# DeltaNet inverse: triangles of two matrices share one matrix, and eight modulation tiles are read in another stage

## The diff under test

A masked triangle of a forward and one of a backward unit, or of two units that are upper and lower, are put side by side in one 128x128 matrix, so that a pair has three batches of two matrices: two packed ones and one of single matrices. Each of the two packed batches has `X` and `T` masked anew in each level (`Xm` by DVE, `Nm` by POOL) with masks `tri` that DVE makes once (`triangles`). In the last level both `X` and `T` are brought up to date for the first batch and taken apart by masks (`last_of`). The modulation tiles added within a pair go from six to four, and those in the slots of the DeltaNet stage from 22 to 30. In a pair the halves stand at other places: two in level 1, one in levels 2, 4 and 6, and three behind the levels. The diff, cut to its core:

```diff
-ADA_PAIR = 6
+ADA_PAIR = 4
 ADA_PAIRS = N_ADA - ADA_PAIR * HEADS // 2
-ADA_AFTER = {W_GATE + ROWS_PAIR // 4 * p + n: many for p in range(HEADS // 2) for n, many in ((2, 1), (3, 2), (4, 2), (5, 1))}
+ADA_AFTER = {W_GATE + ROWS_PAIR // 4 * p + n: 1 for p in range(HEADS // 2) for n in (2, 3, 5, 6)}
 ADA_AFTER.update({W_SWKV + n: 1 + n // 3 for n in range(4)})
 ADA_AFTER.update({W_SWQ + n: 1 for n in (3, 5)})
-ADA_AFTER.update({W_DN + n: 1 + (n % 2 == 0) * (n < 16) for n in range(2, N_REST)})
+ADA_AFTER.update({W_DN + n: 2 for n in range(2, N_REST)})
...
-    batch_n = (4, 3, 3)
+    batch_n = (4, 4, 2)
     amat = [r(f"amat{b}", [P, batch_n[b], P]) for b in range(3)]
-    a_lvl = [r(f"a_lvl{b}", [P, batch_n[b], P]) for b in range(3)]
-    ym_at = mid.where[0] + 2 * size_of([P, sum(batch_n), P])
-    Tm, Xm, Ym = ([mid(f"{n}{b}", [P, batch_n[b], P]) for b in range(3)] for n in ("Tm", "Xm", "Ym"))
+    a_lvl = [r(f"a_lvl{b}", [P, 2, P]) for b in range(2)]
+    tri = r("tri", [P, LEVELS - 1, P])
+    Tm = [mid(f"Tm{b}", [P, 2, P]) for b in range(3)]
+    x_whole = [mid(f"x_whole{b}", [P, 2, P]) for b in range(2)]
+    m_two, x_four, m_one = mid("m_two", [P, 4, P]), mid("x_four", [P, 4, P]), mid("m_one", [P, 2, P])
+    Xm = [m_two[:, 0:2, :], x_four[:, 0:2, :], m_one[:, :, :]]
+    Nm = [m_two[:, 2:4, :], x_four[:, 2:4, :], Tm[2][:, :, :]]
+    ym_at = mid.where[0]
+    Ym = [mid(f"Ym{b}", [P, 2, P]) for b in range(3)]
+    a_lvl.append(mid("a_lvl2", [P, 2, P]))
+    mid.where[0] = max(mid.where[0], ym_at + 2 * SEQ * 4 + 2 * P * 4)
...
     def batch_units(b):
 
-        return [(0, 0), (0, 1), (1, 0), (1, 1)] if b == 0 else [(b - 1, 2 + i) for i in range(3)]
-
-
-    X_BANK, Y_BANK = (4, 5, 3), (2, 1, 0)
+        return [(j, u) for j in range(2) for u in ((2, 3), (0, 1), (4,))[b]]
+
+    def first_of(t, b):
+
+        return t[b][:, :, :] if b == 2 else t[b][:, :, :].rearrange("p (j u) n -> p j u n", u=2)[:, :, 0, :]
+
+    def second_of(t, b):
+
+        return t[b][:, :, :].rearrange("p (j u) n -> p j u n", u=2)[:, :, 1, :]
+
+    GC_BANK, X_BANK, Y_BANK = (2, 4, 5), (2, 4, 5), (1, 3, 0)
...
-            for lvl in range(1, LEVELS):
+            def mask_a(lvl, b):
+
+                if lvl == 1:
+                    pool.wait_ge(t_made, 3 * p + b + 1)
+                if p or lvl > 1:
+                    pool.wait_ge(y_mm, at_level(p, lvl - 1, b))
+                pool.tensor_tensor(a_lvl[b][:, :, :], first_of(amat, b), both(joins[:, lvl, :]), ALU.mult).then_inc(a_masked, 1)
+
+            def mask_t(lvl, b):
+
+                if lvl > 1:
+                    pool.wait_ge(t_upd, at_update(p, lvl - 1, b))
+                pool.tensor_tensor(Nm[b], Tm[b][:, :, :], both(tri[:, lvl - 1, :]), ALU.mult).then_inc(n_masked, 1)
+
+            for b in range(3):
+                mask_a(1, b)
+                if b < 2:
+                    mask_t(1, b)
+            for lvl in range(2, LEVELS):
                 for b in range(3):
-                    if lvl == 1:
-                        pool.wait_ge(t_made, 3 * p + b + 1)
-                    if p or lvl > 1:
-                        pool.wait_ge(y_mm, at_level(p, lvl - 1, b))
-                    pool.tensor_tensor(a_lvl[b][:, :, :], amat[b][:, :, :], joins[:, lvl, :].unsqueeze(1).to_broadcast([P, batch_n[b], P]), ALU.mult).then_inc(a_masked, 1)
+                    mask_a(lvl, b)
+                for b in range(2):
+                    mask_t(lvl, b)
...
-            copy_x(0, 0)
-            copy_x(0, 1)
+                act.activation(Ym[b][:, :, :], y_bank(b), ACT.Copy).then_inc(ym_copied, 1)
+
             gates_to(p, HIGHS_AT["front"])
             for lvl in range(1, LEVELS):
                 copy_y(lvl, 0)
+                if lvl == LEVELS - 1:
+                    copy_whole(0)
                 copy_y(lvl, 1)
+                if lvl == LEVELS - 1:
+                    copy_whole(1)
                 if lvl == 1:
-                    copy_x(0, 2)
+                    copy_x(0)
                 gates_to(p, HIGHS_AT[f"lvl{lvl}"])
                 copy_y(lvl, 2)
-                if lvl < LEVELS - 1:
-                    copy_x(lvl, 0)
-                    copy_x(lvl, 1)
                 if lvl == 4:
                     gate_values(2 * p)
                 if lvl < LEVELS - 1:
-                    copy_x(lvl, 2)
+                    copy_x(lvl)
...
+        def triangles():
+
+            dve.wait_ge(dm_in, 64)
+            dve.wait_ge(le_in, 32)
+            dve.tensor_tensor(joins[:, :, :], joins[:, :, :], dm_raw[:, :, :], ALU.add).then_inc(dm_cast, 1)
+            dve.tensor_copy(dk[:, :, :], dk_raw[:, :, :]).then_inc(dm_cast, 1)
+            side, near_by, pick, odd = amat[0][:, 0, :], amat[0][:, 1, :], amat[0][:, 2, :], amat[0][:, 3, 0:LEVELS]
+            dve.wait_ge(dm_cast, 2)
+            dve.tensor_reduce(odd, dm_raw[:, :, :], axis=AX.X, op=ALU.max)
+            dve.tensor_tensor(side, le[:, 0, :], le[:, 1, :], ALU.subtract)
+            dve.tensor_tensor(keep[:, 3, :], le[:, 3, :], ident[:, :], ALU.subtract)
+            n = stepped(dve.tensor_tensor(near_by, ident[:, :], joins[:, 0, :], ALU.add))
+            dve.wait_ge(own_step, n)
+            dve.tensor_scalar(keep[:, 3, :], keep[:, 3, :], -HUGE, HUGE, ALU.mult, ALU.add)
+            for lvl in range(1, LEVELS):
+                n = stepped(dve.scalar_tensor_tensor(out=pick, in0=side, scalar=odd[:, lvl:lvl + 1], in1=le[:, 1, :], op0=ALU.mult, op1=ALU.add))
+                dve.wait_ge(own_step, n)
+                dve.tensor_tensor(tri[:, lvl - 1, :], pick, near_by, ALU.mult)
+                n = stepped(dve.tensor_tensor(near_by, near_by, joins[:, lvl, :], ALU.add))
+                dve.wait_ge(own_step, n)
+
         normalize(0)
         stream_to(W_GATE + 1)
-        dve.wait_ge(dm_in, 64)
-        dve.tensor_tensor(joins[:, :, :], joins[:, :, :], dm_raw[:, :, :], ALU.add).then_inc(dm_cast, 1)
-        dve.tensor_copy(dk[:, :, :], dk_raw[:, :, :]).then_inc(dm_cast, 1)
+        triangles()
...
         def update_t(p, lvl, b):
 
-            n = batch_n[b]
-            dve.wait_ge(tp_mm, at_update(p, lvl, b))
+            dve.wait_ge(tp_mm, at_turned_t(p, lvl, b))
             if lvl == 1:
                 dve.wait_ge(t_made, 3 * p + b + 1)
             else:
                 dve.wait_ge(t_upd, at_update(p, lvl - 1, b))
-            dve.tensor_tensor(Tm[b][:, :, :], Tm[b][:, :, :], bank[Y_BANK[b]][:, 0:n * P].rearrange("p (u n) -> p u n", n=P), ALU.subtract).then_inc(t_upd, 1)
-
-        def update_x(p, b):
-
-            n = batch_n[b]
+            if b < 2:
+                dve.wait_ge(n_masked, at_packed(p, lvl, b))
+            dve.tensor_tensor(Tm[b][:, :, :], Tm[b][:, :, :], y_bank(b), ALU.subtract).then_inc(t_upd, 1)
+
+        def mask_x(p, lvl, b):
+
+            dve.wait_ge(x_turned, at_level(p, lvl, b))
+            dve.tensor_tensor(Xm[b], x_bank(b), both(tri[:, lvl - 1, :]), ALU.mult).then_inc(m_masked, 1)
+
+        def join_x(p, b):
+
+            dve.wait_ge(x_copied, at_copy(p, LEVELS - 1 + b))
             dve.wait_ge(xp_mm, 3 * p + b + 1)
-            dve.tensor_tensor(Xm[b][:, :, :], Xm[b][:, :, :], bank[X_BANK[b]][:, 0:n * P].rearrange("p (u n) -> p u n", n=P), ALU.subtract).then_inc(x_upd, 1)
+            n = stepped(dve.tensor_tensor(x_whole[b][:, :, :], x_whole[b][:, :, :], x_bank(b), ALU.subtract))
+            dve.wait_ge(own_step, n)
+
+        def last_of(p, b):
+
+            if b == 0:
+                join_x(p, 0)
+                dve.tensor_tensor(x_whole[0][:, :, :], x_whole[0][:, :, :], both(le[:, 2, :]), ALU.mult).then_inc(x_made, 1)
+                dve.wait_ge(tp_mm, (3 * (LEVELS - 2) + 1) * (p + 1))
+                n = stepped(dve.tensor_tensor(Tm[0][:, :, :], Tm[0][:, :, :], y_bank(1), ALU.subtract))
+                dve.wait_ge(own_step, n)
+                dve.tensor_tensor(Tm[0][:, :, :], Tm[0][:, :, :], both(le[:, 2, :]), ALU.mult).then_inc(x_made, 1)
+            elif b == 1:
+                join_x(p, 1)
+                out = x_four[:, :, :].rearrange("p (j d) n -> p j d n", d=2)
+                for d in range(2):
+                    last = dve.tensor_tensor(out[:, :, d, :], x_whole[1][:, :, :], both(le[:, d, :]), ALU.mult)
+                last.then_inc(x_made, 1)
+            else:
+                dve.wait_ge(xp_mm, 3 * p + 3)
+                dve.tensor_tensor(Xm[2], Xm[2], x_bank(2), ALU.subtract).then_inc(x_made, 1)
+
+        next_half = [2 * ADA_PAIRS]
+
+        def halves(many):
+
+            for _ in range(many):
+                ada_half(*divmod(next_half[0], 2))
+                next_half[0] += 1
...
             first_inverse(p, 1)
+            if p == 0:
+                dve.wait_ge(conv_stored[1], 16 * 3 * HEADS // 2)
+            mask_x(p, 1, 0)
             first_inverse(p, 2)
+            mask_x(p, 1, 1)
 
             for lvl in range(1, LEVELS):
                 if lvl == 1:
                     lows_to(p, "front")
```

(119 more changed lines are left out.)

47 lines of the change are left out of this document (27 added, 20 removed).

## The computation

```python
def gated_delta_chunked(q, k, v, g, beta):      # once forwards, once on the reversed sequence
    ...
    decay = jnp.exp(jnp.where(incl, g[..., :, None] - g[..., None, :], -jnp.inf))
    a_kk = jnp.where(strict, jnp.einsum('bhncd,bhnsd->bhncs', k_beta, k) * decay, 0.0)
    t_inv = lax.linalg.triangular_solve(eye + a_kk, jnp.broadcast_to(eye, a_kk.shape),
                                        left_side=True, lower=True, unit_diagonal=True)
    u = jnp.einsum('bhncs,bhnse->bhnce', t_inv, v_beta)
    w = jnp.einsum('bhncs,bhnsd->bhncd', t_inv, k_beta * jnp.exp(g)[..., None])
    ...

def hybrid_layer(x, c, w_ada, ...):
    mod = jnp.dot(jax.nn.silu(c), w_ada) + b_ada            # the modulation
    shift1, scale1, gate1, shift2, scale2, gate2 = jnp.split(mod[:, None, :], 6, axis=-1)
    h = rms_norm(x, norm1_w) * (1.0 + scale1) + shift1
    proj = jnp.dot(h, w_in)
    ...
    x = x + gate1 * jnp.dot(merged, w_out)
    ...
```

## Where the time went without the edit

| | |
|---|---|
| median of 3 runs | 1302.19 us (1298.43 to 1303.35) |
| profiled execution | 1308.02 us, span of the slowest core 1306.2 us |
| spans of the 8 cores | 1250.2 to 1306.2 us |
| PE, PE weight load | 1161.0 us (89%), 967.5 us (74%) |
| DVE, ACT, POOL | 980.6 us (75%), 702.6 us (54%), 189.6 us (15%) |
| moved by DMA | 325.34 MB, mean 249 GB/s |
| chain that ended last | PE 59%, DVE 21%, DMA 10%, ACT 6% |

### Its profile

How to read it: one execution, slowest core, us unless ns; L and a number is a source line. 1 busy time by engine, 2 the same in 40 slices (tenths; PEclk the granted TensorE clock), 3 DMA queues, 4 the chain that set the end, 5 groups by cost and what they waited for, 6 DMA issues and landing times.

```text
span 1306.2 us, 14972 instructions; the slowest of 8 cores (1250.2 to 1306.2 us)
## 1 busy us (share of the span) xinstructions
PE 1161.0 (89%) x5670; PEld 967.5 (74%) x5670; DVE 980.6 (75%) x1261; ACT 702.6 (54%) x1007; POOL 189.6 (15%) x264
## 2 busy tenths in 40 slices
PE   5177789899899988998988989989998999999998
PEld 3166578587788866887877968868876788888886
DVE  1798857778948766676877867858878877877886
ACT  4011143465534557455556555556667766766775
POOL 1000013201212130431613503400000000000000
PEclk9577778889877888899999999988888888888899
DMA  9899867647847679355463552569996999999991
GB/s 282 266 293 285 276 208 261 247 172 242 286 161 276 238 214 342 125 194 197 154 233 134 185 214 104 199 201 329 345 365 207 326 331 336 329 326 337 325 350 68
DMA packets 67975, 325.34 MB, mean 249 GB/s; under 512 B 5728, under 2 KB 13920, under 8 KB 35520
## 3 DMA queue, kind: packets, MB, share of 16 engines
q1 hardware_dynamic: 63936, 311.44, 68.3%
q0 software_dynamic: 3968, 12.95, 3.0%
HBM read 319.12 MB, written 5.24 MB: 248 GB/s over the span
## 4 chain that ended last, share of the span: by engine, by line
PE 59%; DVE 21%; DMA 10%; ACT 6%; issue 3%; SPq 1%; POOL 1%; DVEq 0%; ACTq 0%
PE bank L1577 15%; PE bank L1579 14%; PE bank L1578 14%; DMA raw<-in_adastream_dram 8%; DVE w_lo L1081 7%; DVE front_acc L1134 4%; ACT w_hi L644 3%; PE bank L1885 3%; PE bank L1891 3%; DMA raw<-in_wstream_dram 2%; DVE ada_acc L1055 2%; PE bank L1869 2%; DVE conv L1184 1%; DVE ada_acc L1069 1%; PE bank L1606 1%
## 5 line engine op out<-in xcount | busy, mean ns | idle before, releaser
L1081 DVE TENSOR_TENSOR w_lo<-raw,w_hi 128x1024 fp32r<-128x1024 f32 x270 | 324.2, 1227 | 66.2 <-ACT w_hi L644 65.0
L644 ACT ACTIVATE w_hi<-raw 128x1024 fp32r<-128x1024 f32 x270 | 276.7, 1055 | 77.4 <-PE bank L1579 60.1
L1577 PE MATMUL bank<-w_hi,h_hi 128*128 128x512 f32 x416 | 185.5, 446 | 21.5 <-DVE w_lo L1081 17.7
L1577 PE MATMUL bank<-act_hi,w_hi 128*128 128x512 f32 (+1 forms) x384 | 155.3, 405 | 33.5 <-DVE act_lo L1155 30.6
L1579 PE MATMUL bank<-w_lo,h_hi 128*128 128x512 f32 x416 | 174.6, 420 | 0.0
L1578 PE MATMUL bank<-w_hi,h_lo 128*128 128x512 f32 x416 | 174.4, 419 | 0.0
L1578 PE MATMUL bank<-act_hi,w_lo 128*128 128x512 f32 (+1 forms) x384 | 151.0, 393 | 0.0
L1579 PE MATMUL bank<-act_lo,w_hi 128*128 128x512 f32 (+1 forms) x384 | 150.8, 393 | 0.0
L622 POOL TENSOR_TENSOR a_lvl<-amat,joins 128x384 f32<-128x384 f32 (+1 forms) x72 | 101.8, 1435 | 147.0 <-DVE Tm L1386 96.7
L1577 PEld LDWEIGHTS bank<-act_hi,w_hi 128*128 128x128 f32 x384 | 84.4, 220 | 47.8 <-DVE act_lo L1155 31.0
L1577 PEld LDWEIGHTS bank<-w_hi,h_hi 128*128 128x128 f32 x416 | 85.3, 205 | 46.0 <-DVE w_lo L1081 25.1
(11 more groups left out here) (318 smaller groups left out, 2140.3 us busy)
## 6 DMA issues: line engine op xcount, KB each, us to landing
raw<-in_wstream_dram SPq DMA_DIRECT2D x121, 1024.0 KB, 7.3
raw<-in_adastream_dram SPq DMA_DIRECT2D x80, 1024.0 KB, 6.9
raw_acc<-in_wstream_dram SPq DMA_DIRECT2D x22, 1024.0 KB, 8.6
raw_late<-in_wstream_dram SPq DMA_DIRECT2D x22, 1024.0 KB, 8.6
raw<-in_mostream_dram SPq DMA_DIRECT2D x14, 1024.0 KB, 6.8
raw_acc<-in_mostream_dram SPq DMA_DIRECT2D x10, 1024.0 KB, 6.8
raw<-in_adalast_dram SPq DMA_DIRECT2D x8, 1024.0 KB, 5.9
raw_late<-in_mostream_dram SPq DMA_DIRECT2D x8, 1024.0 KB, 7.0
```

The source lines that it names most:

```text
L644: act.activation(w_hi[q % 4][:, :], raw[buffer(pos)][:, half * PIECE:(half + 1) * PIECE], ACT.Copy).then_inc(hi_done, 1)
L1081: dve.tensor_tensor(w_lo[q % 4][:, :], raw[buffer(POS_W[w])][:, half * PIECE:(half + 1) * PIECE], w_hi[q % 4][:, :].bitcast(FP32), ALU.sub ...
L1577: pe.matmul(out, a_hi, b_hi, start=first, stop=False)
```

## On the chip

Change in run time: +1.6%.

The changed kernel takes 1321.12 us (median of 4 runs, 1320.55 to 1322.41) against 1300.31 us before on the same chip: a ratio of 1.0159, 95% interval 1.0117 to 1.0201. A second chip gave 1.0165 (1.0086 to 1.0244), at 1305.99 us. The forecast was 1283 us, within 1262 to 1303.

The account below looks back on a forecast made before the run. PE was taken to bound the levels before and POOL's five operations after. Levels -34, work behind them +8, DeltaNet stage +5 and masks +2 sum to -19 us, or 1283 us, between 1262 and 1303 us.

Parts of the forecast that it names:

- a level falls from 7.1 to 5.7 us, 34 us in all: Six levels of each pair: 1.4 us less a level over 24 levels, 34 us off the path.
- POOL's five operations bound them after: In the levels: POOL goes from three to five operations of about 1.1 us, 5.5 us, with waits 5.7 us.
- DVE has room: In the levels: DVE is not the bound, since seven of its twelve half tiles leave them.
- three half tiles stand in the serial part; I take 2 us a pair, 8 us: Behind each pair's levels: five more DVE operations in line and three half tiles give back 2 us a pair, 8 us.
- most of the 19 us of eight more tiles hides in the DeltaNet stage, 5 us: DeltaNet stage: eight more tiles are 19 us of DVE, mostly hidden as DVE was idle 50 us; cost 5 us.
- the masks cost 2 us on the path: Masks made once: some twenty small DVE operations, 2 us on the path.
- the strongest way to a slower kernel: POOL and DVE slow each other, levels stay near 7 us, about 1331 us; slower by over 0.5% had chance 0.10.

Follow-up runs that it names:

- packing alone: Changed kernel with six modulation tiles a pair, two halves behind each level, 22 in the DeltaNet stage, as before the change: 1287.47 us, ratio 1.0052 to the kernel before.

## Afterwards

### Why the prediction was wrong

The kernel came out at 1.0159 times the time before, 21 us slower, where 1283 us, 17 us faster, was forecast. The main cause is the order of the DMA stream. Gate weights and modulation tiles pass through the same four raw buffers in turn, and the transfer of a tile waits until the tile four places before it has been used up. In the changed kernel two modulation tiles stand just ahead of gate weights that each pair needs behind its levels, in the state updates s = 0, 1 and 2 and the output. These weights wait for buffers that come free late: one with a half tile that is added only at s = 2, one with weights that are split only at s = 0. With the two tiles moved one and two weight tiles later in the stream, and every engine doing the same operations in the same order, the kernel took 1268.22 us in place of 1305.99 us on the same chip, a ratio of 0.9884 to the kernel before instead of 1.0165.

- **That a level falls from 7.1 to 5.7 us, 34 us in all, because PE bounds the levels before and POOL's five operations bound them after; and that DVE has room.** The saving came out right, the reason for the new bound did not. The levels took 44.8 us a pair and now take 35.9: 4 x 8.9 = 36 us. The level that repeats evenly went from 7.1 to 5.3 us, the mean step from 8.1 to 6.6, so the size was in part luck. POOL's operations on 256 columns took 731 to 1000 ns, not 1.1 us, 4.5 us a level; in the even level that the page's chain shows, it does not pass POOL but goes from PE to DVE and back (DVE from 571.28 to 574.09 us, in a level from 569.91 to 575.16 us). DVE had room only by the half tiles that left: with four, eight and ten half tiles between the first and the last Y matmul the levels took 35.7, 39.4 and 43.6 us. With ten there, as in the kernel before (twelve in a pair), packing won nothing (ratio 1.0052, 1.0012 to 1.0091), though not by DVE's time alone: 8.49 us of the levels of one pair were a wait for weights whose buffer a half tile had held.
- **That "three half tiles stand in the serial part; I take 2 us a pair, 8 us" for what lies behind the levels.** This is the step that failed. It counted DVE's operations there and not what the late half tiles hold. From s = 0 to the end of a pair it took 35.0 us in place of 28.3; with the new stream order, with the same operations at the same places, 27.6 us. The five more operations in line cost no more than forecast: they lie ahead of s = 0, and from the last Y matmul to s = 0 it took 7.6 to 7.7 us in place of 6.4. The forecast asked what the moved operations cost on their engine, and never which buffer they free and which transfer waits for it. All pairs and the way to the merge together took 33.7 us longer than with the new order (263.5 + 84.2 + 21.9 against 238.9 + 77.9 + 19.1).
- **That most of the 19 us of eight more tiles hides in the DeltaNet stage, 5 us.** Wrong in size: 12.6 us between two kernels that differ there in the tiles alone, 14 us between the kernel before and the changed one. DVE was idle for 50 of 197 us there, and still the tiles did not hide. Why is open: with more tiles ACT waited 18.3 us for weights by DMA in this stage where it waited 5.0, and PE 14.2 us for split weights where it waited 4.0 (core 4, 270 to 476 us), but no run separates late weights from DVE's time.
- **That the masks cost 2 us on the path.** Wrong in size: the way from the DeltaNet stage to the first pair grew by 9.6 us, and making the masks a second time added 5.9 us. The 18 operations of the loop take 284 to 351 ns each, 5.6 us in all, and none of it is hidden.
- **That POOL and DVE slowing each other might keep a level near 7 us, the strongest way to a slower kernel.** It did not come about: the levels shrank by as much as forecast, and the loss came from outside them.

Without the held buffers the sum is this: the pairs with the way to the merge took 335.9 us with the new stream order and 367.3 before, -31 us, of which the levels make 36 and the rest of the pairs gives back 5; the DeltaNet stage adds 14, and the way to the first pair, with the masks, 10. That is -7 us (by the ratio of the whole kernel, 0.9884, it was -15, between -22 and -8). The 34 to 38 us of late weights turn it into a loss.

The Trainium skill, "Perfetto Trace Analysis", section "Optimization Strategy", says that the same gap repeating on the engine that should be full can mean that there is no room for the next tile. The trace agrees in part: the gap repeats in each pair (5.89 and 4.92 us of DMA in one of them). But the number of buffers was the same in both kernels, and the order in which they come free made the gap.

### What to carry to other kernels

When work that reads a streamed tile is moved later, look at the stream as well as at the engine: with n buffers in turn, every tile's transfer waits for the use of the tile n places before it, so write down that pair for each weight tile the critical part needs. A filler operation of 1.2 us, one in each of four pairs, cost 17 us here because it held a buffer, and a change of order alone, no operation moved, was worth 38 us. And when a change takes load off one engine (PE here), test it with the filler work of the next engine in place: with all of DVE's half tiles left in the levels, packing gained nothing, in part by their time and, as the trace has it, in part by late weights, as the stream still had its old order.

### What the runs showed of the hardware

- A wait for weights costs more than its length. From s = 0 to the end of the second pair the kernel with the new stream order, whose chain has no DMA there, was granted 1.00 of TensorE's clock and the changed kernel, which waits twice, 0.90, on the same chip; PE was busy for 23.2 and 26.3 us with the same 148 matmuls. In the first of the two waits PE was busy for 2.9 of 8.4 us, and in the 4 us behind it the granted clock was 0.50. On the first chip the same part of the changed kernel took 38.1 us at 0.82. In the fourth pair of that run PE was busy for 1.9 of the 4 us from 858 to 862 us, still at 1.00, and the matmuls of 512 columns behind them took 0.23 us each and then 0.43 us:

```profile
862.70 0.23 PE bank L1732
...
863.21 0.43 PE bank L1731
863.64 0.43 PE bank L1732
```

  The Trainium skill, "TensorE: Matmul & The Clock Gate", section "What's actually happening", has two levels, 1.2 and 2.4 GHz; 0.43 and 0.23 us are these two.
- A half tile on DVE took 1.28 us by itself and 1.66 us on average in levels in which POOL was busy for two thirds of the time (packing alone). The Trainium skill, "Perfetto Trace Analysis", section "Optimizing Scalar/DVE Operations", says that the two engines share a read port of SBUF; which of the operations held it no run here shows.
- POOL's mean for a mask fell from 1606 and 1350 ns at 512 and 384 columns to 1000, 852 and 731 ns at 256, below the line through the first two (1.1 us). Those means held waiting as well as work.
